# MLA heads 0 to 14: attention probabilities transposed in 32x32 blocks on VectorE and put in place by a DRAM round trip, in place of TensorE transposes

**Profile.** How to read it: one execution, slowest core, us unless ns; L and a number is a source line. 1 busy time by engine, 2 the same in 40 slices (tenths; PEclk the granted TensorE clock), 3 DMA queues, 4 the chain that set the end, 5 groups by cost and what they waited for, 6 DMA issues and landing times.

```text
span 2168.5 us, 50089 instructions
## 1 busy us (share of the span) xinstructions
PE 2141.5 (99%) x20795; PEld 1715.8 (79%) x20795; DVE 1284.7 (59%) x2558; ACT 836.7 (39%) x1726; POOL 1175.3 (54%) x829
## 2 busy tenths in 40 slices
PE   8999999999999999999999999999999999999999
PEld 6888887788888767777777777777779788888877
DVE  5465467877850666666666666666652476656621
ACT  4122212333320354555555555555432444444410
POOL 5555566688766264544555544544566453443455
PEclk9999999999999999999999999999999999999999
DMA  4322323333332143333333333333534322222132
GB/s 131 88 78 78 88 88 91 94 97 97 97 110 96 42 126 87 83 82 83 82 92 83 88 87 91 88 90 92 145 79 126 107 78 54 67 56 54 54 129 95
DMA packets 368490, 193.77 MB, mean 89 GB/s; under 512 B 124411, under 2 KB 348793, under 8 KB 367881
## 3 DMA queue, kind: packets, MB, share of 16 engines
q1 hardware_dynamic: 368074, 190.50, 31.8%
q10 hardware_dynamic: 191, 0.07, 0.0%
HBM read 159.18 MB, written 18.52 MB: 82 GB/s over the span
## 4 chain that ended last, share of the span: by engine, by line
PE 93%; DVE 3%; POOL 1%; ACT 1%; issue 1%; DMA 0%; SPq 0%; DVEq 0%; POOLq 0%; ACTq 0%
PE ps L1452 21%; PE ps L161 16%; PE ps L162 15%; PE ps L163 15%; PE ps L1691 4%; PE ps L1707 3%; PE ps L1566 2%; PE ps L1737 2%; PE ps L1680 2%; PE ps L2791 2%; PE ps L1606 1%; PE ps L1651 1%; PE ps L1599 1%; PE ps L1638 1%; PE ps L2775 1%
## 5 line engine op out<-in xcount | busy, mean ns | idle before, releaser
L152 POOL TENSOR_TENSOR w_lo<-raw,w_hi 128x1024 fp32r<-128x1024 f32 (+1 forms) x163 | 416.1, 2553 | 13.6
L149 POOL TENSOR_SCALAR w_hi<-raw 128x1024 fp32r<-128x1024 f32 (+1 forms) x163 | 182.3, 1118 | 399.6 <-PE ps L163 383.2
L161 PE MATMUL ps<-h_hi,w_hi 128*128 128x512 f32 x616 | 242.9, 394 | 2.9 <-DVE h_lo L1129 1.7
L162 PE MATMUL ps<-h_lo,w_hi 128*128 128x512 f32 x616 | 240.8, 391 | 0.0
L163 PE MATMUL ps<-h_hi,w_lo 128*128 128x512 f32 x616 | 240.7, 391 | 0.0
L1452 PE MATMUL ps<-mixed_k,raw 128*64 128x264 f32 x1024 | 146.6, 387 | 0.0
L1452 PE MATMUL ps<-mixed_r,raw 128*64 128x264 f32 x1024 | 144.0, 387 | 0.2 <-ACT ws_b L1771 0.2
L161 PEld LDWEIGHTS ps<-h_hi,w_hi 128*128 128x128 f32 x616 | 116.1, 188 | 28.7 <-DVE h_lo L1129 2.6
L1452 PE MATMUL ps<-mixed_g,raw 128*64 128x264 f32 x1024 | 137.6, 387 | 0.0
L163 PEld LDWEIGHTS ps<-h_hi,w_lo 128*128 128x128 f32 x616 | 116.1, 189 | 24.4
L162 PEld LDWEIGHTS ps<-h_lo,w_hi 128*128 128x128 f32 x616 | 116.2, 189 | 23.1
(11 more groups left out here) (499 smaller groups left out, 5793.4 us busy)
## 6 DMA issues: line engine op xcount, KB each, us to landing
raw<-in_rwkv_w_in_dram SPq DMA_DIRECT2D x64, 512.0 KB, 4.4
raw<-in_w_up_dram SPq DMA_DIRECT2D x44, 512.0 KB, 3.9
raw<-in_w_in_dram SPq DMA_DIRECT2D x41, 512.0 KB, 3.9
raw<-in_w_down_dram SPq DMA_DIRECT2D x22, 512.0 KB, 3.5
raw<-in_mla_w_in_dram SPq DMA_DIRECT2D x22, 512.0 KB, 4.0
sb_kept<-xT SPq DMA_DIRECT2D x16, 528.0 KB, 2.6
xT<-sb_kept SPq DMA_DIRECT2D x16, 528.0 KB, 3.8
raw<-in_mla_w_out_dram SPq DMA_DIRECT2D x16, 512.0 KB, 3.6
```

The source lines that it names most:

```text
L149: nc.gpsimd.tensor_scalar(w_hi[s][:, 0:width], raw[s][:, 0:width], 1.0, 0.0, ALU.mult, ALU.add).then_inc(split_hi, 1)
L152: nc.gpsimd.tensor_tensor(w_lo[s][:, 0:width], raw[s][:, 0:width], w_hi[s][:, 0:width].bitcast(F32), ALU.subtract).then_inc(split_ready, 1)
L161: nc.tensor.matmul(dst, w[0], x[0], start=start, stop=False)
L162: nc.tensor.matmul(dst, w[0], x[1], start=False, stop=False)
```

**Starting point.**

| | us |
|---|---|
| median of 3 runs | 2170.64 |
| lowest, highest | 2168.44, 2171.16 |
| the profiled execution | 2170.27 |
| its span in the trace | 2168.5 |

**Reference program.**

```python
MLA_HEADS, QK_NOPE, QK_ROPE, V_HEAD, N_META, Q_BLOCK = 16, 128, 64, 128, 16, 128

def _causal_block_attention(q_nope, q_rope, k_nope, k_rope, v):
    L = q_nope.shape[1]
    scale = (QK_NOPE + QK_ROPE) ** -0.5
    neg = jnp.finfo(jnp.float32).min
    bounds = [(0, N_META)] + [(s, min(s + Q_BLOCK, L)) for s in range(N_META, L, Q_BLOCK)]
    outs = []
    for s, e in bounds:
        sc = (jnp.einsum('bqhd,bkhd->bhqk', q_nope[:, s:e], k_nope[:, :e])
              + jnp.einsum('bqhr,bkr->bhqk', q_rope[:, s:e], k_rope[:, :e])).astype(jnp.float32) * scale
        mask = jnp.arange(s, e)[:, None] >= jnp.arange(e)[None, :]
        p = jax.nn.softmax(jnp.where(mask, sc, neg), axis=-1).astype(v.dtype)
        outs.append(jnp.einsum('bhqk,bkhd->bqhd', p, v[:, :e]))
    return jnp.concatenate(outs, axis=1)

def _mla_mixer(x, pos, w_in, q_norm, w_q_up, kv_norm, w_kv_up, w_out):
...
    o = _causal_block_attention(q_nope, q_rope, k_nope, k_rope, v).reshape(B, L, D_INNER)
    return (o * jax.nn.silu(g)) @ w_out
```

**Modification.** For heads 0 to 14 the TensorE transposes and the PSUM copies are left out. VectorE transposes each block of probabilities in 32x32 squares within SBUF (`blocked`): into `wa_in`, used for blocks 0 to 2 one after the other, and into a new `p_last` for block 3. A square is then transposed inside but not in its place. SyncE writes the squares to a DRAM buffer `p_scr` in four DMAs for each block, 128 bytes for each run (`write_blocks`), which puts them in place, and reads the block back into `probT` with two DMAs (`read_turned`), the second of them for the 16 last keys. The values of head h-1 now come after the scores of block 2 of head h and not ahead of block 0's transposes, but for the last head. The loads of weight units are taken from a generator, two for each head, between the writes and reads in SyncE's program order; six units are loaded ahead of the first head. `gated(h - 1)` on VectorE moves behind `blocked(2)`. Head 15 keeps its TensorE transposes.

```diff
@@ -289,7 +289,7 @@
         x_turned = sem("x_turned")
         x_copied = sem("x_copied")
 
-        x_land = [sem(f"x_land{t}") for t in range(QB)]
+        x_land = [sem(n) for n in ("x_land0_p_blocked", "x_land1_p_written", "x_land2_p_here", "x_land3")]
         low = region(0)
         gates = low("gates", [P, 16, T1])
         conv_hi = low("conv_hi", [P, 4, T1], F32R)
@@ -2433,6 +2433,10 @@
         assert put.end <= 121
         probT, z_t = xT[:, 0:5, 0:T1], xT[:, 7, 0:T1]
         prob = xT[:, 5:7, :].rearrange("p a b -> p (a b)")
+        p_last = region(154)("p_last", [P, T1 + 32])
+        p_scr = [nc.dram_tensor(f"p_scr{t}", [P * (t + 1), P], F32, kind="Internal").ap() for t in range(QB)]
+        p_blocked, p_written, p_here = x_land[0:3]
+        LANDED0 = 16
         put = region(64)
         o_tok = put("o_tok", [P, QB, D])
         squares = put("squares", [P, QB, D])
@@ -2757,19 +2761,66 @@
             slot = T2 * (1 - t % 2)
             return prob[:, slot + at:slot + at + n]
 
+        def blocks_of(t):
+
+            return (wa_in[:, 0:P], wa_in[:, P:3 * P], wa_in[:, 0:3 * P], p_last[:, 0:T1])[t]
+
+        def spill_of(t):
+
+            return p_last[96:P, T1:T1 + 32] if t == QB - 1 else wa_in[96:P, 3 * P + 32 * t:3 * P + 32 * t + 32]
+
+        def write_blocks(sp, h, t):
+            sp.wait_ge(p_blocked, LANDED0 + 4 * h + t + 1)
+            if t == 0:
+                ge(sp, p_here, LANDED0 + 128 * h)
+            for a in range(4):
+                sp.dma_start(p_scr[t].rearrange("(b i) q -> i b q", i=32)[:, :, 32 * a:32 * a + 32],
+                             blocks_of(t)[32 * a:32 * a + 32, :].rearrange("i (b j) -> i b j", j=32)).then_inc(p_written, 16)
+
+        def read_turned(sp, h, t):
+            q = slice(P * t, P * t + P)
+            sp.dma_start(probT[:, 0:t + 1, q], p_scr[t].rearrange("(c p) q -> p c q", p=P)).then_inc(p_here, 16)
+            sp.dma_start(probT[0:N_META, t + 1, P * t + P - 32:P * t + P], spill_of(t)[0:N_META, :]).then_inc(p_here, 16)
+
+        def turned_by_dma(sp, h, loads):
+
+            written = LANDED0 + 256 * h
+            write_blocks(sp, h, 0)
+            write_blocks(sp, h, 1)
+            next(loads, None)
+            sp.wait_ge(p_written, written + 128)
+            ge(sp, oo_mm, h)
+            read_turned(sp, h, 0)
+            read_turned(sp, h, 1)
+            write_blocks(sp, h, 2)
+            next(loads, None)
+            sp.wait_ge(p_written, written + 192)
+            read_turned(sp, h, 2)
+            write_blocks(sp, h, 3)
+            sp.wait_ge(p_written, written + 256)
+            read_turned(sp, h, 3)
+
+        def unit_loads(sp):
+            for unit in MLA_UNITS:
+                load_mla(sp, unit)
+                yield
+            for k in range(3):
+                load_out_rows(sp, k)
+                yield
+
         def turn_bank(t):
             return 2 + t % 2
 
         def spill_cols(h, t):
 
             at = P * min(t + 1, QB - 1)
-            return (turn_bank(t) if t < QB - 1 else value_bank(0) if h < MH - 1 else 2), at
+            return (turn_bank(t) if t < QB - 1 else 2), at
 
         def turn(pe, h, t):
             pe.wait_ge(sc_norm, 4 * h + t + 1)
-            if h or t >= 2:
-                pe.wait_ge(pt_ev, 4 * h + (0, 0, 1, 2 if h < MH - 1 else 3)[t])
-            if h and t == QB - 1:
+            if t >= 2:
+                pe.wait_ge(pt_ev, (1, 3)[t - 2])
+            if t == QB - 1:
                 pe.wait_ge(zt_ev, h)
             for c in range(t + 1):
                 nc.tensor.transpose(ps[:, turn_bank(t), P * c:P * c + P], prob_cols(t, P * c, P), ident[:])
@@ -2782,7 +2833,10 @@
         def values(pe, h):
 
             e, bank = h % 2, value_bank(h)
-            pe.wait_ge(pt_ev, 4 * h + 4)
+            if h < MH - 1:
+                pe.wait_ge(p_here, LANDED0 + 128 * (h + 1))
+            else:
+                pe.wait_ge(pt_ev, 4)
             pe.wait_ge(fill_act, ACT_AFTER[FILL_AT["v2", h // 2]])
             if h:
                 pe.wait_ge(zt_ev, h)
@@ -2835,11 +2889,13 @@
             scores(pe, h, 1)
             between(0)
             first_out(pe, h, 0)
-            if h:
+            if h == MH - 1:
                 values(pe, h - 1)
-            turn(pe, h, 0)
-            turn(pe, h, 1)
+                turn(pe, h, 0)
+                turn(pe, h, 1)
             scores(pe, h, 2)
+            if 0 < h < MH - 1:
+                values(pe, h - 1)
             between(1)
             if h == MH - 2:
                 fill(pe, FILL_AT["gate", MH - 1], range(5, KD))
@@ -2850,8 +2906,9 @@
             if h + AHEAD < MH:
                 fill(pe, FILL_AT["gate", h + AHEAD], range(2, 5) if h == MH - 3 else range(4, KD))
             first_out(pe, h, 3)
-            turn(pe, h, 2)
-            turn(pe, h, 3)
+            if h == MH - 1:
+                turn(pe, h, 2)
+                turn(pe, h, 3)
 
         def out_pe(pe):
 
@@ -2888,8 +2945,10 @@
             slots = items_of(h)
             for t in range(QB):
                 act.wait_ge(sc_max, 4 * h + t + 1)
-                if h or t >= 2:
-                    act.wait_ge(pt_mm, 4 * h + max(t - 1, 0))
+                if h == MH - 1 and t >= 2:
+                    act.wait_ge(pt_mm, t - 1)
+                elif h or t >= 2:
+                    act.wait_ge(p_blocked, LANDED0 + 4 * h + max(t - 1, 0))
                 dst = prob_cols(t, 0, keys(t))
                 if t == QB - 1:
                     dst = dst.rearrange("p (a b) -> p a b", a=2)
@@ -2944,41 +3003,58 @@
                 nc.vector.tensor_scalar(p, p, prec[:, t % 2:t % 2 + 1], None, ALU.mult).then_inc(sc_norm, 1)
 
             def turned_out(t):
-                dve.wait_ge(pt_mm, 4 * h + t + 1)
-                if h:
-                    dve.wait_ge(oo_mm, h)
+                dve.wait_ge(pt_mm, t + 1)
+                dve.wait_ge(oo_mm, h)
                 bank, at = spill_cols(h, t)
                 nc.vector.tensor_copy(probT[0:N_META, t + 1, P * t + P - 32:P * t + P], ps[0:N_META, bank, at + P - 32:at + P])
                 nc.vector.tensor_copy(probT[:, 0:t + 1, P * t:P * t + P],
                                       ps[:, turn_bank(t), 0:P * (t + 1)].rearrange("p (a b) -> p a b", b=P)).then_inc(pt_ev, 1)
-            turns = h % 2 == 1 and h < MH - 1
+
+            def blocked(t):
+                dve.wait_ge(sc_norm, 4 * h + t + 1)
+                if t == 0:
+                    ge(dve, p_here, LANDED0 + 128 * h)
+                elif t == 2:
+                    dve.wait_ge(p_written, LANDED0 + 256 * h + 128)
+                nc.vector.transpose(blocks_of(t), prob_cols(t, 0, P * (t + 1)))
+                slot = T2 * (1 - t % 2) + P * (t + 1)
+                nc.vector.transpose(spill_of(t), prob[96:P, slot:slot + 32]).then_inc(p_blocked, 1)
+            last = h == MH - 1
+            turns = h % 2 == 1 and not last
             maximum(0)
             maximum(1)
             normalise(0)
             normalise(1)
             if not turns and h < MH - 1:
                 rope_parts(dve, h + 1)
-            if h:
+            if last:
                 gated(dve, h - 1)
-            turned_out(0)
-            turned_out(1)
+            for t in range(2):
+                turned_out(t) if last else blocked(t)
             maximum(2)
             if turns:
                 rope_turned(dve, h // 2 + 1)
             normalise(2)
+            if not last:
+                blocked(2)
+                if h:
+                    gated(dve, h - 1)
             if h == MH - 2:
                 gate_out(dve, MH - 1)
             maximum(3)
             if turns:
                 rope_parts(dve, h + 1)
             normalise(3)
+            if not last:
+                blocked(3)
             if h + 1 < MH:
                 for kind in ("ka", "qn", "kb"):
                     low_out(dve, (kind, h + 1))
             if h + AHEAD < MH - 1:
                 gate_out(dve, h + AHEAD)
-            turned_out(2)
-            turned_out(3)
+            if last:
+                turned_out(2)
+                turned_out(3)
 
         def z_low(pool, h):
             pool.wait_ge(zt_ev, h + 1)
@@ -3010,11 +3086,13 @@
                 sp.dma_start(h_rows_kept, h_rows[:]).then_inc(s_h, 16)
                 for n in range(4, 7):
                     load_in(sp, n)
-                for unit in MLA_UNITS:
-                    load_mla(sp, unit)
-                for k in range(2):
-                    load_out_rows(sp, k)
-                load_out_rows(sp, 2)
+                loads = unit_loads(sp)
+                for _ in itertools.islice(loads, 6):
+                    pass
+                for h in range(MH - 1):
+                    turned_by_dma(sp, h, loads)
+                for _ in loads:
+                    pass
                 sp.wait_ge(unit_done, UNIT_AT["gate", MH - 1] + 1)
                 sp.wait_ge(s_h, 48)
```

**Forecast.** TensorE was taken to bound the stage. Stands of 10 us in 15 heads, 150, less 21 for freed transposes, plus 129 us, gave 2300 us, range 2235 to 2375; slower 0.94.

**After the run.** Change in run time: +7.1%.

| | us |
|---|---|
| kernel before, median | 2169.54 |
| changed kernel, median of 4 runs | 2322.66 |
| changed kernel, lowest and highest | 2320.45, 2325.91 |
| ratio with its 95% interval | 1.0706 [1.0688, 1.0725] |
| span of its profiled execution | 2318.6 |

The account below looks back on a forecast made before the run.

Parts of the forecast that it names:

- main step: SyncE's second load in each head waits for Pool's split, 1.1 us into the next head; read 2 and write 3 start behind it.
- TensorE's stand: In each of 15 heads TensorE stands some 10 us before the values, 150 us; 6 or 14 us in other cases.
- The last landing: Read 3, the last read back from DRAM, lands 15 us after the next head's start, an estimate.
- the read of block 2: In SyncE's chain it follows the second load, moved by about 5.5 us into the head, and takes 0.7 us.
- the write: Write of block 3: 2048 packets of 128 bytes at 30 ns on 16 engines, 3.9 us, with about 1.7 to land.
- The read: Read of block 3 back from DRAM: like the 512 packets that landed after 3.2 us.
- ready for the values: TensorE reaches the values at about 5 us into the head: 4.1 before, plus one set of scores of about 1 us.
- The freed transposes: TensorE transposes left out in the heads: 14 a head, about 1.4 us; 15 heads give back some 21 us.
- "About even" for VectorE: On VectorE, 32x32 transposes of the same sizes replace the copies, at about even cost.

**Why the prediction was right in its range and main step, and wrong in several terms.**

**The main cause is where one weight load stands in SyncE's program.** The changed kernel took 2322.66 us against 2169.54. With that load moved behind the read of block 3, and nothing else changed, it took 2217.24 us: 105 of the 153 us. SyncE issues its DMAs in program order, and while it waits for a semaphore nothing behind goes out. The load may go out only when Pool has split an earlier unit, 2.0 us into the next head; the write of block 3, whose data were ready 4.3 us ahead of that head, stood behind it. So its way through DRAM (10.0 us from the load's issue to the last landing) was run inside the next head, with TensorE and VectorE both standing for it. The prediction had said just this, from the trace of the kernel before: there the load goes out 0.02 us behind Pool's split, 1.1 us into the next head, and what stands behind it can't go sooner. This step held. The Trainium skill, "DMA: Bandwidth & Descriptors", section "Anatomy of one DMA — SWDGE (gpsimd) path", says that DMA engines do not wait on semaphores and that any such wait happens on the issuing sequencer before dispatch. The trace agrees for SyncE: with the load's wait ahead of it the write of block 3 was issued at 5.1 us into the next head, without it 3.7 us ahead of that head.

**TensorE's stand was put at 10 us a head; it was 6.4 us** (96.0 us over 15 heads). In one head followed through it was 6.0 us, and the 4 us too many are in two places. The last landing was expected 15 us into the head and came after 12.0. Of these 3 us, 1.1 are the load: the prediction let the read of block 2 wait until the load was moved, at 5.5 us, and it went out right behind the load's issue, so the write of block 3 was issued at 5.1 us and not at 6.2. Another 1.6 us are the write: it was put at 5.6 us, 3.9 for its 128-byte packets at the 30 ns that the mean packet of the kernel before takes, and then 1.7 to land, for which no row was given; from its first issue to the read behind it 4.0 us passed, of which 2.2 were four issues one behind the other and 1.8 the rest of the last landing. The read took 2.9 us and not 3.2. And TensorE was ready for the values 6.0 us into the head and not 5, 0.67 of it a wait for Pool on the way. The size of the packets hardly matters: with the packets of the writes four times as large the kernel was only 12 us faster, and one 64 KB write landed after 2.0 us in place of 2.4. The Trainium skill, "DMA: Bandwidth & Descriptors", section "Anatomy of one DMA — SWDGE (gpsimd) path", has a fixed cost of about 2 us for a DMA on the gpsimd path, most of it for the receipt of the write. For SyncE's writes the trace agrees in kind: 16 KB landed after 1.5 us, so a large part doesn't depend on the size, but this part is smaller than 2 us, and no run here shows what it is spent on.

**The clock was not in the sum and belonged there.** After some 6 us without work TensorE's granted clock was 0.54 while the values ran, and they took 4.46 us and not 2.40. Over the 15 heads the values took 68.6 us in place of 36.0, so 33 us. With the load moved they took 2.40 us in a head with no stand. But the clock was at its lower level in other stretches of that kernel, after waits of 1.9 to 3.8 us for the low part of the keys: 0.94 over the heads. The Trainium skill, "TensorE: Matmul & The Clock Gate", section "Part 1: The HAM clock gate (the "warmup" mystery)", has 1.2 GHz as the level of an idle engine and 2.4 GHz as that of a busy one; 0.54 over a stretch in which the clock went back up near the end is in line with that.

**The freed transposes were counted as 21 us and were worth nothing.** The prediction took the distance between two matmuls, 0.1 us, times 14 times 15, as if TensorE had nothing to wait for behind them. With the round trip left out, and blocks, values and gating in their old places, so that little but the TensorE transposes was missing, the kernel took 2171.21 us, no faster than before. TensorE was 99% busy, but it ran in a loop with Pool: Pool's split takes 4.3 us from its start, which needs the end of one fill, and the next head's first fill needs that split. In the kernel before Pool was done only 0.2 us ahead of that fill. The transposes lay in that time and in the time of an exponential; without them TensorE waited 0.67 and 0.53 us in a head, 10.3 and 5.4 us in all (14.4 and 9.3 us by its weight loads, against 1.2 and 2.1 before). This is read from the waits; no run made Pool faster.

**"About even" for VectorE was right in amount and wrong in effect.** The copies became 32x32 transposes of much the same length, but three things moved ahead of the low part of the keys, on which TensorE's next fill waits: the transposes of blocks 2 and 3 and the gating. Putting the transposes of blocks 2 and 3 back to the head's end gave 11 us, putting the values and the gating back 17 us. The first figure holds some clock too: over the heads it went from 0.98 to 1.00. The prediction had neither.

So the 153 us are: 105 for the load's place; 18 for the rest of the round trip (2199.64 us with its writes and reads left out), of which 12.5 are again a load ahead of a read, in the last such head; 11 for the place of two block transposes (2188.47 us with them back at the head's end); 17 for the later values and gating (2171.21 us with these back too); and 2 for all else, in which the 21 us of saved TensorE work were to be seen and were not. The steps were measured one on top of the other, so each holds with the ones before it undone; in another order they may come out otherwise.

That the prediction of 2300 us (2235 to 2375) held the time is right in the mechanism and in part luck in the number. Its stand was 54 us too long (150 against 96 us); what it left out is 33 us of clock, 31 us more of waits for Pool, VectorE and ScalarE than before, and some 11 us that I don't place. The saving of 21 us was in its sum, and a part of those waits is what ate it.

**What to carry to other kernels.**

When DMAs with tight deadlines and prefetches share one issuing engine, look up in the trace when each prefetch's wait ends; whatever stands behind it can't be issued sooner. Here moving the prefetch behind one read was worth 105 us, and packets four times as large 12. An engine that is 99% busy may not give back what is taken from it if a loop through another engine is nearly as long: look for the chain from its work to the helper and back, and count the slack of that loop first. When work is moved on an engine with idle time, list what it now stands ahead of, and who waits for that.

**What the runs showed of the hardware that I had not expected.**

In this kernel writes of 128-byte runs into DRAM cost little more than of 512-byte runs: 2.4 against 2.0 us to land for 64 KB, 12 us over the whole kernel. TensorE's clock fell to its lower level not only after stands of 6 us but also after some waits of 2 to 4 us (2.81 us ahead of a stretch at 0.51). VectorE's transposes in 32x32 squares of fp32 within SBUF are about as fast as its copies out of PSUM: 0.71 us for 128x512 against 0.67. The Trainium skill, "VectorE: DVE Perf Modes", section "The three transpose paths", says that VectorE transposes only within 32x32 blocks; that is how the kernel uses it, with the DMA left to put the squares in place, and no run here tries another way.
